# Final norm of a two-layer backbone: block turns before the factor, factor applied in the PSUM copy, output in four transfers

**Profiler page.** One profiled execution on the slowest core, in us unless ns is written; L12 is line 12 of the kernel. 1 busy time (PEld: TensorE's weight loads), 2 busy tenths in 40 slices (PEclk: granted clock), 3 DMA queues, 4 the chain that ended last, 5 costly groups with the idle time before them and its releaser, 6 DMA issues.

```text
span 1268.7 us, 11292 instructions
## 1 busy us (share of the span) xinstructions
PE 1042.4 (82%) x4176; PEld 481.7 (38%) x4176; DVE 386.5 (30%) x832; ACT 270.9 (21%) x483; POOL 150.2 (12%) x143
## 2 busy tenths in 40 slices
PE   5799969997369999989835999997683988788863
PEld 3244426333224343333313646444562333333323
DVE  2199995101611122112015213337314111110102
ACT  3305454414400000000005202124431000000003
POOL 1007790000200110100120000000001000000010
PEclk9899989999679999999876999999895998899886
DMA  9975553974359999999459112111035899999932
GB/s 321 388 259 214 183 194 140 339 270 201 157 196 366 383 382 404 419 411 425 205 205 348 69 66 75 59 66 67 1 133 223 331 400 402 397 403 402 406 151 98
DMA packets 65582, 322.19 MB, mean 254 GB/s; under 512 B 4234, under 2 KB 4579, under 8 KB 53234
## 3 DMA queue, kind: packets, MB, share of 16 engines
q1 hardware_dynamic: 57760, 296.76, 60.1%
q0 software_dynamic: 7120, 23.54, 4.9%
q10 hardware_dynamic: 642, 1.08, 0.3%
HBM read 303.27 MB, written 18.09 MB: 253 GB/s over the span
## 4 chain that ended last, share of the span: by engine, by line
PE 50%; issue 21%; DMA 9%; DVE 8%; POOL 5%; ACT 4%; SPq 1%; POOLq 0%; DVEq 0%; PEldq 0%; ACTq 0%
PE ps L699 12%; PE ps L910 6%; PE ps L713 6%; DVE ps L1550 5%; PE ps L882 5%; PE ps L906 4%; PE ps L613 4%; POOL V L531 3%; DMA UB<-token_rows 3%; PE ps L967 2%; DMA ring<-in_ada_w 2%; PE ps L626 2%; PE ps L643 2%; DMA H<-in_moe_w_up 2%; PE ps L947 1%
## 5 line engine op out<-in xcount | busy, mean ns | idle before, releaser
L699 PE MATMUL ps<-ring,UB 128*64 128x512 f32 x976 | 243.8, 604 | 7.6 <-DVE V L1442 3.1
L699 PEld LDWEIGHTS ps<-ring,UB 128*64 128x64 f32 x976 | 83.4, 139 | 151.7 <-issue 144.0
L1435 DVE COPY V<-ps 128x512 f32<-128x512 f32 (+1 forms) x32 | 17.9, 558 | 349.7 <-PE ps L613 349.7
L713 PE MATMUL ps<-ring,V 128*64 128x512 f32 x480 | 119.7, 649 | 1.4 <-issue 0.8
L1550 DVE SCALAR_TENSOR_TENSOR ps<-UB,cw,ps 128x512 f32<-128x512 f32 (+1 forms) x174 | 118.8, 709 | 4.0
L613 PE MATMUL ps<-cst,UB 128*128 128x128 f32 x320 | 53.2, 314 | 77.6 <-DMA UB<-token_rows 71.5
L848 PE MATMUL ps<-H,ring 128*128 128x512 f32 x256 | 114.7, 607 | 2.6 <-ACT H L1035 2.6
L557 POOL DMA_INDIRECT expert_rows<-V,wrow x39 | 38.1, 977 | 520.1 <-ACT V L1069 380.1
L1058 ACT ACTIVATE V<-ps 64x512 f32<-64x512 f32 x39 | 23.0, 591 | 332.4 <-PE ps L699 332.4
L910 PE MATMUL ps<-H,ring 128*128 128x256 f32 (+1 forms) x256 | 88.8, 500 | 6.4 <-ACT H L1035 5.4
L531 POOL TENSOR_TENSOR V<-V,zrow 128x512 f32<-128x512 f32 x60 | 76.3, 1271 | 106.9 <-ACT zrow L1117 98.6
(11 more groups left out here) (223 smaller groups left out, 1027.8 us busy)
## 6 DMA issues: line engine op xcount, KB each, us to landing
ring<-in_moe_w_gate SPq DMA_DIRECT2D x26, 2048.0 KB, 18.8
ring<-in_moe_w_up SPq DMA_DIRECT2D x24, 2048.0 KB, 17.6
ring<-in_moe_w_down SPq DMA_DIRECT2D x24, 2048.0 KB, 18.4
ring<-in_ada_w SPq DMA_DIRECT2D x19, 2048.0 KB, 16.5
ring<-in_conv_pw_w SPq DMA_DIRECT2D x6, 2048.0 KB, 19.0
ring<-in_diff_w_qkv SPq DMA_DIRECT2D x6, 2048.0 KB, 15.0
W<-in_ada_w SPq DMA_DIRECT2D x5, 2048.0 KB, 8.0
H<-in_moe_w_gate SPq DMA_DIRECT2D x4, 2048.0 KB, 11.4
```

The lines of the kernel that those rows point to most:

```text
L699: mm = pe.matmul(dst, hT[:, b, k * P + h * MH:k * P + (h + 1) * MH], w[:, k, :], start=(k == 0), stop=(k == KC - 1))
L713: mm = pe.matmul(down_out(h)[c * MH:(c + 1) * MH, :], eaT[:, k * P + h * MH:k * P + (h + 1) * MH], down[:, k, c * 512:(c + 1) * 512], star ...
```

**Starting point.**

- median of 3 runs: 1276.1 us (1273.73 to 1279.82)
- profiled execution, its own time: 1270.19 us
- profiled execution, span: 1268.7 us
- mean granted TensorE clock: 0.912 of full speed
- PE busy: 1042.4 us (82%)
- DVE busy: 386.5 us (30%)
- ACT busy: 270.9 us (21%)
- end of the last expert gather's flight (start of line 1089): 1244.74 us
- first output transfer issued: 1264.41 us

**Computes.**

```python
D_MODEL, SEQ, CTX_LEN, DEPTH, NORM_EPS = 1024, 256, 256, 2, 1e-6

def _rms_norm(x, g):
    x32 = x.astype(jnp.float32)
    y = x32 * lax.rsqrt(jnp.mean(x32 * x32, axis=-1, keepdims=True) + NORM_EPS)
    return (y * g.astype(jnp.float32)).astype(x.dtype)

def reference(...):
    for i in range(DEPTH):          # layer 0: Conformer convolution, layer 1: differential attention
        ...
        if last:
            y = _moe(h2_lat.reshape(-1, d), router_w, router_b, moe_w_gate[i], moe_w_up[i], moe_w_down[i])
            lat = lat + m_lat[5] * y.reshape(bsz, seqlen, d)
    return _rms_norm(lat, final_norm_g)     # (1, 256, 1024), float32
```

**Change tried.** The sums of squares are now formed with the token as partition: the squares are the weights and one column of 1/1024 is what is multiplied, so that the factor is 128 x 2 instead of 128 x 256. VectorE multiplies the chunks by the gain alone, before the factor exists, and TensorE turns these blocks. The factor, now one number per partition, is applied when PSUM is copied out: ScalarE takes the first 512 columns of each token tile, VectorE the last 512. Each half tile has its own transfer of 256 KB.

```diff
@@ sync engine
-            sp.wait_ge(fin_c, 2 * KC // 4)
             for t in range(2):
-                sp.dma_start(out[0, t * P:(t + 1) * P, :], Wt[:, t, :]).then_inc(out_w, 16)
-            sp.wait_ge(out_w, 32)
+                for h, done in enumerate((fin_c, fin_d)):
+                    cols = slice(h * 512, (h + 1) * 512)
+                    sp.wait_ge(done, t + 1)
+                    sp.dma_start(out[0, t * P:(t + 1) * P, cols], Wt[:, t, cols]).then_inc(out_w, 16)
+            sp.wait_ge(out_w, 64)
@@ tensor engine
-            norm("fin", Vt, CTX, 2)
+            def factor_rows():
+                for t in range(2):
+                    for k in range(KC):
+                        chunk_done(pe, n_sq, "fin", k)
+                        mm = pe.matmul(ps[:, 2, t:t + 1], Vt[:, k, CTX + t * P:CTX + (t + 1) * P], C(C_MEAN, 1),
+                                       start=(k == 0), stop=(k == KC - 1))
+                mm.then_inc(n_ms, 1)
+
+            factor_rows()
             for t in range(2):
                 for h in range(2):
+                    if t and h == 0:
+                        pe.wait_ge(moes[1].mix_x, KC)
                     for k in range(4):
-                        chunk_done(pe, n_h, "fin", 4 * h + k)
+                        pe.wait_ge(fin_g, 4 * h + k + 1)
                         mm = turn(ps[:, 4 + 2 * t + h, k * P:(k + 1) * P],
                                   H[:, 4 * h + k, CTX + t * P:CTX + (t + 1) * P])
                     mm.then_inc(fin_t, 1)
@@ scalar engine
             squares(CTX, lambda k: (moes[1].mix_x, k + 1))
-            take_factor("fin", 2, CTX)
-            for g in range(4):
-                act.wait_ge(fin_t, g + 1)
-                act.copy(Wt[:, g // 2, (g % 2) * 512:(g % 2 + 1) * 512], ps[:, 4 + g, :]).then_inc(fin_c, 1)
+            act.wait_ge(n_ms, NORM["fin"] + 1)
+            act.activation(fin_r, ps[:, 2, 0:2], ACT.Ln, bias=epsc[:, 0:1]).then_inc(n_log, 1)
+            act.wait_ge(n_log, FACTORS["fin"])
+            act.activation(fin_r, fin_r, ACT.Exp, scale=-0.5).then_inc(n_inv, 1)
+            act.wait_ge(n_inv, FACTORS["fin"])
+            for t in range(2):
+                act.wait_ge(fin_t, 2 * t + 1)
+                act.mul(Wt[:, t, 0:512], ps[:, 4 + 2 * t, :], fin_r[:, t:t + 1]).then_inc(fin_c, 1)
@@ vector engine
             v.wait_ge(moes[1].mix_x, KC)
+            for k in range(KC):
+                v.tensor_scalar(H[:, k, CTX:NTOK], X[:, k, CTX:NTOK], colB[:, B_FIN + k:B_FIN + k + 1], None,
+                                ALU.mult).then_inc(fin_g, 1)
             v.wait_ge(n_inv, FACTORS["fin"])
-            for k in range(KC):
-                v.scalar_tensor_tensor(H[:, k, CTX:NTOK], X[:, k, CTX:NTOK], colB[:, B_FIN + k:B_FIN + k + 1],
-                                       R[:, CTX:NTOK], ALU.mult, ALU.mult).then_inc(n_h, 1)
+            for t in range(2):
+                v.wait_ge(fin_t, 2 * t + 2)
+                v.tensor_scalar(Wt[:, t, 512:D], ps[:, 5 + 2 * t, :], fin_r[:, t:t + 1], None,
+                                ALU.mult).then_inc(fin_d, 1)
```

More of the change, by code:

```diff
@@ L293, in build @@
         wo_p, wo_x = sem("wo_p"), sem("wo_x")
-        fin_t, fin_c, out_w = sem("fin_t"), sem("fin_c"), sem("out_w")
+        fin_g, fin_t, fin_c, fin_d, out_w = (sem(n) for n in ("fin_g", "fin_t", "fin_c", "fin_d", "out_w"))
+        fin_r = t1[:, 10, 0:2]
         hs_pad = sem("hs_pad")
```

**Predicted.** It took a serial chain through all engines to bound the last 17 us; 3.5 us saved at the last copy plus 1.9 at the transfers make 5.4, so 1276.1 becomes 1270.7 us, range 1265 to 1276.5.

**Outcome.** New time over old: 0.9949, so faster.

Over 22 runs of each, the kernel before takes 1274.85 us (1270.63 to 1283.81) and the changed one 1268.91 us (1260.22 to 1277.15). The ratio is 0.9949, 95% interval 0.9933 to 0.9966: 6.5 us less, with 4.3 to 8.5 in the interval. The profiled execution after took 1268.89 us, with a span of 1267.4.

What follows compares the result with a forecast made beforehand.

Steps and rivals of the forecast that it cites:

- The serial chain through all engines bounds the tail: Last 17 us: sums, Ln, table load, Exp, gain and factor, turns, last copy, then both transfers, ending at 1268.7.
- The one-column sums cost about as much as what they replace (4.0 us against 3.93): Sums on TensorE: 32 records take 4.0 us, from about 1252.2 to 1256.3, hardly longer than the 3.93 us replaced.
- The estimate of 0.125 us each: Price per one-column record of the sums, from twelve records with 16 columns that had 1.5 us busy.
- Its own sum: Forecast's times: sums from about 1252.2 to 1256.3 in 4.0 us; turns to 1259.7 to 1260.3, last copy near 1260.9.
- The clock stays full under the sums: TensorE during the sums: the clock there is full, so 32 records take 4.0 us.
- The strongest way to the other side: One-column matmuls at half clock or bound by weight loads, 8 us instead of 4; slower overall had chance 0.06.
- The turns take 3.4 to 4.0 us, at half clock; the last copy ends 3.5 us earlier: 16 turns follow the sums, ending 1259.7 to 1260.3; the last copy ends near 1260.9, 3.5 us before 1264.39.
- 11.56 was forecast: End of the one-column sums on TensorE, put at about 1256.3 in the profile before; 11.56 us of the tail.
- The last transfer needs 2.4 us instead of 4.3, so 1.9 more are saved: Output transfers: with three of four quarters under way, the last needs about 2.4 us instead of 4.3, saving 1.9.
- The slower requests that the forecast feared: Output: small requests of 2 KB rows slow the four transfers, part of the adverse case ending at 1278 us.
- The forecast of 5.4 us: Whole saving in the tail: 3.5 us at the last copy plus 1.9 at the transfers, giving 1270.7 us.
- the two likeliest cases that it named: Whole kernel: faster by over 0.5%, chance 0.41, or within 0.5%, chance 0.53; half a per cent is 6.4 us.

**Why the prediction was right, and where a term was off.**

The main cause is measured: the turning of the 16 blocks no longer waits for the norm's factor, and the output no longer leaves in one lump behind the last copy. From the weighing of the gathered expert rows to the end it took 23.96 us before and 18.02 us after, 5.94 less. The medians of 22 runs differ by 5.94 us too (1274.85 and 1268.91), with a ratio of 0.9949 (0.9933 to 0.9966); that the two agree to the hundredth is chance, as the interval runs from 4.3 to 8.5 us. With the gain made to wait for the factor again the tail took 20.41 us, 2.39 more; with two whole transfers behind the last copy on top of that, 22.46 us, 2.05 more; and 1.50 us then remains against the kernel before. These shares hold in this order only: whole transfers alone, put back into the changed kernel, cost 1.26 us (19.28), in a trace whose last copy came 0.35 us earlier.

*The serial chain through all engines bounds the tail.* Right. With the sums made twice, nothing absorbed the extra work: the tail grew by 6.64 us, to 24.66.

*The one-column sums cost about as much as what they replace (4.0 us against 3.93).* Right, and a little better. The 32 records took 3.60 us behind the turned blocks, against 3.74 us for the 16 wide ones on the chain before. The estimate of 0.125 us each came from 12 records with 16 columns; of the one-column records 33 fill 3.3 us at full clock, 0.10 us each. (Its own sum was off by 0.1 us twice, in opposite directions: 1252.2 and 4.0 make 1256.2 and not 1256.3, and 1260.3 with a copy of 0.7 makes 1261.0 and not 1260.9.)

*The clock stays full under the sums.* Right for this trace, with less margin than I saw, and in part by luck. It rose to full about 0.4 us after they began (granted clock 0.97 from 1256.85 to 1260.45) and fell to half as the turns began. In three executions with the same sums, those with later gains or whole transfers or both, the last 0.3 to 0.7 us of the sums already ran at half; there the clock had also risen earlier, and the sums ended at 10.97 to 10.98 us of the tail, so nothing was lost. With every sum made twice, the second half ran at half clock, at twice the price: 32 records in 7.0 us instead of 3.3. The strongest way to the other side was thus a real mechanism; it cost nothing here because the sums were over, or nearly so, by the time the clock fell. The Trainium skill (TensorE: Matmul & The Clock Gate, Part 4) says that turning blocks does not bring the clock to full, since transposes don't count as TensorE being busy in the same way. The trace disagrees for these float32 turns. In the changed kernel with whole transfers put back, the first weight load of the sums starts at 1246.27 and the first sum at 1246.38, so TensorE had only turned blocks since 1243.11, after 18.30 us of idling. The granted clock is 0.50 up to 1246.10, 0.72 in the next tenth of a microsecond and full from 1246.20 on. By the measurement, the clock rose under turns alone.

```profile
1245.50:1246.00 0.50, 0.50 (x5) 0.50 (x4) 0.50 (x3) 0.49 (x2) 0.00 (x0) 0.50 0.00 0
1246.10:1246.20 0.10, 0.10 (x3) 0.10 (x2) 0.10 (x1) 0.10 (x1) 0.00 (x0) 0.72 0.00 0
1246.20:1246.27 0.07, 0.07 (x3) 0.07 (x2) 0.07 (x1) 0.07 (x1) 0.00 (x0) 1.00 0.00 0
```

*The turns take 3.4 to 4.0 us, at half clock; the last copy ends 3.5 us earlier.* The turns were right at 3.45 us, the saving too small: the last copy ended 4.36 us earlier. 0.49 us of the miss lies in the sums (they ended at 11.07 us of the tail where 11.56 was forecast), the rest in taking the upper end of the turns, of which the last copy, a little longer than 0.7 us, gave back some.

*The last transfer needs 2.4 us instead of 4.3, so 1.9 more are saved.* This is the term that was too large: it took 2.73 us and saved 1.58. The 2.4 was put down without a working. It holds where the quarters are spaced: with only the transfers split in the kernel before, issued over 3.62 us, the end came 2.38 us after the last copy, and with the gain made to wait for the factor in the changed kernel, issued over 3.02 us, 2.36. The change issues all four within 2.02 us, and their bytes run as one train. The changed kernel from 1262 to 1268 us in 40 slices:

```profile
DMA  0000000000003999999999999999990000000000
GB/s 0 0 0 0 0 0 0 0 0 0 0 0 150 423 382 437 423 383 410 382 423 383 437 423 382 396 382 423 396 342 14 0 0 0 0 0 0 0 0 0
```

There is no gap in the 1.05 MB. From the first issue to the end it is 4.39 us, against 4.29 before, where both transfers went out at once. So the end now seems to hang on when the first transfer can leave (1263.01 us), which is set by the factor (1262.26) and one copy, and no longer on the last turn alone; this is read from the rows, no run moved the factor by itself. The chain of waits, which has no row for these transfers, names the turns and the last copy. The slower requests that the forecast feared are real but small: over two full microseconds of the train the rows of 2 KB moved at 406 GB/s here (1264.1 to 1266.1) and the rows of 4 KB at 422 before (1265.4 to 1267.4), 4% less. On the 2.6 us that the 1.05 MB take, that is an estimated 0.1 us.

*The remaining 1.50 us, with the gain after the factor and two whole transfers put back.* The forecast had no such term, and in the changed kernel the cheaper gains run under the sums. By the traces 0.22 us of it is the earlier end of the sums (10.98 us against 11.20), no more than the same code moves by itself. 0.43 is the shorter way from there to the factor, whose Ln to Exp take 1.77 us instead of 2.21. 0.87 lies between the factor and the end of the last copy: VectorE paced the turns before, and its eight gains by one multiplication take 2.19 us, against 3.25 for those with two, while the copy with a factor is 0.16 us longer. The transfers give back 0.02.

The Trainium skill (VectorE: DVE Perf Modes, "The perf-mode tier table") gives a tensor_scalar on float32 in SBUF twice the rate, and by its section "Why PSUM operands drop a tier" float32 with an operand in PSUM runs at the single rate. The trace fits: an estimate from the 481 ns of the gain by two multiplications and the 347 ns by one, both on 256 columns, is a fixed part of 213 ns and 1.05 ns a column, if the second runs at twice the rate of the first. For the copy of 512 columns from PSUM that makes 749 ns, and it took 752.

The forecast of 5.4 us thus came close to 5.94 by two misses that partly cancel, +0.86 at the last copy and -0.32 at the transfers. The measured 0.51% lies on the line between the two likeliest cases that it named, faster by over 0.5% and within 0.5%, and its sum already stood close to that line. A share from the placement of the rest of the program was not found and is not excluded: with the gain after the factor and two whole transfers put back, the ratio was 0.9977 (0.9951 to 1.0002), where the tail alone would make 0.9988.

**What to carry to other kernels.**

A norm's factor that belongs to a row commutes with a turn of the block: apply it as a number per partition in the copy out of PSUM, and turn while it is being made. Split the output where it becomes ready, but count the bytes: once the pieces leave faster than the DMA engines move them (here four of 256 KB within 2.02 us, which took 2.6 us to move), the last piece waits for those before it. Where run-to-run noise (here 7 us in the experts' stage alone) is larger than the effect, measure from an anchor in the trace behind the noisy stage, and let many runs confirm the sum only. One trace per variant is blind below what the same code moves by itself, here 0.3 us.

**What the runs showed of the hardware.**

- One-column float32 matmuls with 128 x 128 weights cost 0.10 us a record at full clock and 0.21 us at half. With every sum made twice, the granted clock was full for 3.3 us of them and then at half for the 7.0 us of the rest, with no idle gap. Before the change it was full from 1252.6 to 1259.4 us, through 256-column matmuls, 2.88 us of idling and the first turns. A TensorE that is 100% busy in the profile may still be at half clock.
- The granted clock rose from half to full while TensorE had done nothing but turn float32 blocks (from 1243.11 us, full at 1246.20), after 18.30 us of idling.
- With the four transfers of 256 KB spaced over 3.0 to 3.6 us, the end of the span came 2.36 to 2.38 us after the last copy; with 1.05 MB issued at once, 4.31 to 4.34 us after it.
- Two full microseconds of output bytes moved at 406 GB/s in rows of 2 KB and at 418 to 422 in rows of 4 KB.
- The same stage, with the same code, ran at 403 GB/s in one execution and at 388 in another, and took 290.1 and 297.1 us.
